# Up projection: weight sums on VectorE, first taps, history and tail copies on ScalarE

### What is the reference?

```python
def causal_dwconv(x, hist, w):
    K = w.shape[0]
    T = x.shape[1]
    xx = jnp.concatenate([hist.astype(x.dtype), x], axis=1)
    out = xx[:, 0:T] * w[0]
    for i in range(1, K):
        out = out + xx[:, i:i + T] * w[i]
    return out, xx[:, T:]
...
    h = x + mix @ w_out
    up = rmsnorm(h, norm_ffn_g) @ ffn_up
    up, new_hist_ffn = causal_dwconv(up, hist_ffn, ffn_conv_w)
    ga_f, gv_f = jnp.split(up, 2, axis=-1)
    out = h + (jax.nn.silu(ga_f) * gv_f) @ ffn_down
```

### What was edited?

Per pair, the four weight sums go from GpSimd to VectorE. The first tap of both rows goes from VectorE to ScalarE (a scaled copy), and the history and tail copies go from GpSimd to ScalarE. GpSimd has nothing left in the loop. The orders of VectorE's and ScalarE's loops are laid anew, and the counts that the semaphores wait for follow. Cut to that:

```diff
+
+        def later_after(n, q, k):
+
+            return 4 * n + 2 * (1 - q) + k
 
...
+                e.wait_ge(up_conv, later_after(n, 0, 2))
                 e.activation(facc[0], facc[0], ACT.Silu).then_inc(m_copy, 1)
+
+            def samples(q):
+                return fx[q][:, 2 + TP:ROW3].rearrange("p (b n) -> p b n", n=SEG3)
+
+            def history(n, q):
+                if n >= 1:
+                    e.wait_ge(up_conv, later_after(n - 1, q, 2))
+                    e.wait_ge(up_tail, 2 * n - q)
+                e.activation(samples(q)[:, :, 0:2], hist[:, 2 * n + q], ACT.Copy).then_inc(up_hist, 1)
+
+            def tails_of(n, q):
+                u = 2 * n + q
+                e.wait_ge(m_sum, sum_after(("c12", "c21")[q], n))
+                if q == 0:
+                    e.wait_ge(m_copy, copy_after("c11", n))
+                e.activation(tail[:, u, 0:2], fx[q][:, TP:TP + 2], ACT.Copy)
+                e.activation(tail[:, u, 2:18].rearrange("p (b k) -> p b k", k=2), samples(q)[:, :, 4:SEG3], ACT.Copy).then_inc(up_tail, 1)
+
+            def first_tap(n, q):
+                e.wait_ge(up_hist, 2 * n + 2 - q)
+                e.wait_ge(m_sum, sum_after(("c12", "c21")[q], n))
+                if q == 0:
+                    e.wait_ge(m_copy, copy_after("c11", n))
+                if n >= 1:
+                    e.wait_ge(up_act, n)
+                e.activation(facc[q], fx[q][:, 0:ROW3 - 2], ACT.Copy, scale=fw[:, 2 * n + q, 0:1]).then_inc(up_first, 1)
 
             def store_act(n):
                 e.wait_ge(up_act, n + 1)
                     high_w(4)
             high_w(5)
             c11_copy(0)
+            for q in (1, 0):
+                history(0, q)
             high_w(6)
             high_w(7)
             for n in range(1, PAIRS):
                 high_w(7 * n + 1)
+                first_tap(n - 1, 1)
+                tails_of(n - 1, 1)
                 high_w(7 * n + 2)
                 p1_copy(n)
+                first_tap(n - 1, 0)
+                tails_of(n - 1, 0)
                 high_w(7 * n + 3)
+                history(n, 1)
                 high_w(7 * n + 4)
                 high_w(7 * n + 5)
+                history(n, 0)
                 silu(n - 1)
                 high_w(7 * n + 6)
                 c11_copy(n)
                     e.wait_ge(m_mm, 7 * PAIRS - 1 + h)
                 e.activation(uhi[h][:, 0:n], raw_u[t % SLOTS][:, 0:n], ACT.Copy).then_inc(w_hi, 1)
 
+            first_tap(PAIRS - 1, 1)
+            tails_of(PAIRS - 1, 1)
             for t in range(2):
                 high_act(0, t)
+            first_tap(PAIRS - 1, 0)
+            tails_of(PAIRS - 1, 0)
             silu(PAIRS - 1)
             split_down(0, 0)
             for t in range(2, 6):
...
                 src = (W11, S2_[n % 2], W21, S1_, W12, W22[n % 2], S2_[n % 2])[r]
                 e.tensor_tensor(ulo[j % 2], src, uhi_f[j % 2], ALU.subtract).then_inc(m_lo, 1)
 
+            def weight_sum(n, s):
+
+                m = 4 * n
+                if s == 1:
+                    e.wait_ge(in21, 16 * (n + 1))
+                    e.wait_ge(in22[n % 2], 16 * (n // 2 + 1))
+                    if n >= 1:
+                        e.wait_ge(m_lo, 7 * (n - 1) + 4)
+                    out, a, b, op = S1_, W21, W22[n % 2], ALU.add
+                elif s == 2:
+                    e.wait_ge(in11, 16 * (n + 1))
+                    e.wait_ge(w_sum, m + 1)
+                    if n >= 2:
+                        e.wait_ge(m_lo, 7 * (n - 1))
+                    out, a, b, op = S2_[n % 2], S1_, W11, ALU.subtract
+                elif s == 3:
+                    e.wait_ge(w_sum, m + 1)
+                    out, a, b, op = W21, W11, W21, ALU.subtract
+                else:
+                    e.wait_ge(in12, 16 * (n + 1))
+                    e.wait_ge(w_sum, m + 2)
+                    e.wait_ge(m_lo, 7 * n + 2)
+                    out, a, b, op = S2_[n % 2], W12, S2_[n % 2], ALU.subtract
+                e.tensor_tensor(out, a, b, op).then_inc(w_sum, 1)
+
             e.tensor_copy(gain_f, gain[:, G_FFN:G_FFN + KC])
             low_w(0)
+            for s in (1, 2, 3):
+                weight_sum(0, s)
             low_w(1)
             h_sum(i, 1)
 
...
                 e.wait_ge(m_mm, 7 * n + 4)
                 e.wait_ge(m_sum, sum_after("u3", n))
                 if n >= 1:
-                    e.wait_ge(up_tail, 2 * n)
-                    e.wait_ge(up_conv, 6 * n)
+                    e.wait_ge(up_tail, 2 * n - 1)
                 else:
                     e.wait_ge(f_in, 32)
+                    for x in fx:
+                        e.memset(x[:, 0:2], 0.0)
                 second_half(fx[1], 4 * (n % 2) + 3, u3)
 
             def c21(n):
 
             def c12(n):
                 e.wait_ge(m_mm, 7 * n + 7)
+                if n >= 1:
+                    e.wait_ge(up_tail, 2 * n)
                 second_half(fx[0], 4 * (n % 2) + 3, u2)
 
             def tap(n, q, k):
-                x, u = fx[q], 2 * n + q
-                if k == 0:
-                    e.wait_ge(up_hist, 2 * n + 2 - q)
-                    e.wait_ge(m_sum, sum_after(("c12", "c21")[q], n))
-                    if q == 0:
-                        e.wait_ge(m_copy, copy_after("c11", n))
-                    if n >= 1:
-                        e.wait_ge(up_act, n)
-                    e.tensor_scalar(facc[q], x[:, 0:ROW3 - 2], fw[:, u, 0:1], None, ALU.mult).then_inc(up_conv, 1)
+                if k == 1:
+                    e.wait_ge(up_first, 2 * n + 2 - q)
                 else:
-                    e.wait_ge(up_conv, 6 * n + 3 * (1 - q) + k)
-                    e.scalar_tensor_tensor(out=facc[q], in0=x[:, k:ROW3 - 2 + k], scalar=fw[:, u, k:k + 1], in1=facc[q],
-                                           op0=ALU.mult, op1=ALU.add).then_inc(up_conv, 1)
+                    e.wait_ge(up_conv, later_after(n, q, 1))
+                e.scalar_tensor_tensor(out=facc[q], in0=fx[q][:, k:ROW3 - 2 + k], scalar=fw[:, 2 * n + q, k:k + 1], in1=facc[q],
+                                       op0=ALU.mult, op1=ALU.add).then_inc(up_conv, 1)
 
             def gated(n):
                 e.wait_ge(m_copy, copy_after("silu", n))
             for k in range(HALF_K):
                 low_x(5, k)
             low_w(5)
+            weight_sum(0, 4)
             c22(0)
             low_w(6)
+            weight_sum(1, 1)
             low_w(7)
+            weight_sum(1, 2)
             c21(0)
-            tap(0, 1, 0)
             for n in range(1, PAIRS):
                 low_w(7 * n + 1)
                 c12(n - 1)
+                weight_sum(n, 3)
+                low_w(7 * n + 2)
+                weight_sum(n, 4)
                 tap(n - 1, 1, 1)
-                low_w(7 * n + 2)
-                tap(n - 1, 1, 2)
-                tap(n - 1, 0, 0)
                 low_w(7 * n + 3)
                 add_u2(n)
-                tap(n - 1, 0, 1)
+                tap(n - 1, 1, 2)
                 low_w(7 * n + 4)
                 add_u3(n)
-                tap(n - 1, 0, 2)
+                tap(n - 1, 0, 1)
                 low_w(7 * n + 5)
                 c22(n)
+                tap(n - 1, 0, 2)
                 low_w(7 * n + 6)
+                if n + 1 < PAIRS:
+                    weight_sum(n + 1, 1)
                 gated(n - 1)
                 if n + 1 < PAIRS:
                     low_w(7 * n + 7)
+                    weight_sum(n + 1, 2)
                 c21(n)
-                tap(n, 1, 0)
 
             def low_act(part, t):
                 e.wait_ge(act_hi, FQ * part + t + 1)
...
-            def history(n, q):
-                if n == 0:
-                    e.wait_ge(f_in, 32)
-                    if q == 1:
-                        for x in fx:
-                            e.memset(x[:, 0:2], 0.0)
-                else:
-                    e.wait_ge(up_conv, 6 * n - 3 * q)
-                segs = fx[q][:, 2 + TP:ROW3].rearrange("p (b n) -> p b n", n=SEG3)
-                e.tensor_copy(segs[:, :, 0:2], hist[:, 2 * n + q]).then_inc(up_hist, 1)
-
-            def tails_of(n):
-                e.wait_ge(m_sum, sum_after("c12", n))
-                for q in (1, 0):
-                    u = 2 * n + q
-                    segs = fx[q][:, 2 + TP:ROW3].rearrange("p (b n) -> p b n", n=SEG3)
-                    e.tensor_copy(tail[:, u, 0:2], fx[q][:, TP:TP + 2])
-                    e.tensor_copy(tail[:, u, 2:18].rearrange("p (b k) -> p b k", k=2), segs[:, :, 4:SEG3]).then_inc(up_tail, 1)
-
-            for n in range(PAIRS):
-                if n > 0:
-                    tails_of(n - 1)
-                weight_sum(n, 4)
-                history(n, 1)
-                if n + 1 < PAIRS:
-                    weight_sum(n + 1, 1)
-                history(n, 0)
-                if n + 1 < PAIRS:
-                    weight_sum(n + 1, 2)
-                    weight_sum(n + 1, 3)
-            tails_of(PAIRS - 1)
```

(18 more changed lines are left out.)

### What does the profiler show before the change?

The page is one execution under the profiler, slowest core; times in us unless marked ns, Lnnn a source line. Parts: engine busy times, 40 slices in busy tenths (PEclk is TensorE's granted clock), DMA queues, the critical chain, the costliest instruction groups (busy, mean ns, idle before and its releaser), DMA issues.

```text
span 2961.7 us, 50555 instructions
## 1 busy us (share of the span) xinstructions
PE 2770.2 (94%) x20801; PEld 2683.9 (91%) x20801; DVE 1776.8 (60%) x2284; ACT 935.7 (32%) x1399; POOL 924.0 (31%) x625
## 2 busy tenths in 40 slices
PE   4999999997998898997699999999999989999999
PEld 4999999996887578997699999999999989999999
DVE  4345422225453562445999999999999973333332
ACT  3123222322145352222433333333333332222211
POOL 3000000000123010014777777777777730000000
PEclk8999999998798896998799999999999999999999
DMA  5523222223034003352223333323323362323233
GB/s 155 162 88 101 81 81 83 82 86 122 1 115 142 12 1 108 123 160 65 69 102 115 106 102 114 106 100 114 108 100 112 110 231 87 129 88 130 88 88 119
DMA packets 111374, 302.26 MB, mean 102 GB/s; under 512 B 13474, under 2 KB 36642, under 8 KB 108490
## 3 DMA queue, kind: packets, MB, share of 16 engines
q1 hardware_dynamic: 97490, 265.77, 27.4%
q10 hardware_dynamic: 13608, 33.67, 3.8%
q0 software_dynamic: 144, 1.11, 0.1%
HBM read 266.66 MB, written 38.04 MB: 103 GB/s over the span
## 4 chain that ended last, share of the span: by engine, by line
PE 40%; DVE 6%; issue 3%; DMA 1%; ACT 0%; DVEq 0%; SPq 0%; ACTq 0%
PE ps L754 40%; DVE arena L2384 4%; DVE u_lo L2304 2%; DMA arena<-in_w_dn 0%; DVE arena L2376 0%; DVE arena L2385 0%; DMA act_spill<-arena 0%; DVE act_lo L2444 0%; DVE u_lo L2450 0%; ACT u_hi L1812 0%; DVE arena L2373 0%; DVEq L2302 0%; DVE arena L2340 0%; ACT u_hi L1735 0%; SPq L733 0%
## 5 line engine op out<-in xcount | busy, mean ns | idle before, releaser
L754 PE MATMUL ps<-comb_hi,u_hi 128*128 128x272 f32 x2464 | 641.9, 292 | 30.2 <-POOL comb_lo L2611 23.3
L754 PE MATMUL ps<-comb_lo,u_hi 128*128 128x272 f32 x2464 | 637.8, 290 | 0.0
L2595 POOL TENSOR_TENSOR arena<-arena 128x1024 f32<-128x1024 f32 x176 | 520.7, 2969 | 0.0
L754 PEld LDWEIGHTS ps<-comb_hi,u_hi 128*128 128x128 f32 x2464 | 467.3, 190 | 37.4 <-POOL comb_lo L2611 24.7
L1845 DVE TENSOR_TENSOR w_lo<-w_whole,w_hi 128x1024 fp32r<-128x1024 f32 x146 | 183.7, 1260 | 514.4 <-ACT w_hi L1360 513.9
L754 PE MATMUL ps<-x_hi,w_hi 128*128 128x256 f32 (+1 forms) x2080 | 440.5, 293 | 38.4 <-DVE w_lo L1845 33.5
L754 PEld LDWEIGHTS ps<-comb_lo,u_hi 128*128 128x128 f32 x2464 | 469.2, 190 | 0.0
L1735 ACT ACTIVATE u_hi<-arena 128x1024 fp32r<-128x1024 f32 x308 | 321.0, 1055 | 456.0 <-PE ps L754 449.2
L2304 DVE TENSOR_TENSOR u_lo<-arena,u_hi 128x1024 fp32r<-128x1024 f32 x308 | 450.5, 1463 | 8.8 <-ACT u_hi L1735 2.8
L754 PE MATMUL ps<-x_lo,w_hi 128*128 128x256 f32 (+1 forms) x2080 | 431.5, 289 | 0.0
L754 PE MATMUL ps<-x_hi,w_lo 128*128 128x256 f32 (+1 forms) x2080 | 430.8, 289 | 0.0
(11 more groups left out here) (240 smaller groups left out, 3317.8 us busy)
## 6 DMA issues: line engine op xcount, KB each, us to landing
arena<-in_w_up SPq DMA_DIRECT2D x176, 512.0 KB, 4.2
w_whole<-in_w_proj SPq DMA_DIRECT2D x96, 512.0 KB, 3.7
arena<-in_w_dn SPq DMA_DIRECT2D x64, 384.0 KB, 3.1
arena<-in_w_dn SPq DMA_DIRECT2D x64, 320.0 KB, 2.8
w_whole<-in_w_o SPq DMA_DIRECT2D x32, 512.0 KB, 3.9
act_spill<-arena ACTq DMA_DIRECT2D x44, 272.0 KB, 2.1
arena<-act_spill SPq DMA_DIRECT2D x4, 2992.0 KB, 10.7
w_whole<-in_w1c SPq DMA_DIRECT2D x16, 512.0 KB, 3.4
```

The lines of the kernel that those rows point to most:

```text
L754: return e.matmul(out, lhsT, rhs, start=start, stop=stop, skip_group_check=True)
L2595: e.tensor_tensor(out, a, b, op).then_inc(w_sum, 1)
```

### How fast was the old version?

| what | before |
|---|---|
| median of 3 runs | 2967.59 us (2963.54 to 2973.05) |
| span of the profiled execution | 2961.7 us |
| PE busy, of the span | 2770.2 us (94%) |
| DVE busy | 1776.8 us (60%) |
| ACT busy | 935.7 us (32%) |
| POOL busy | 924.0 us (31%) |
| `low_w` on DVE, 308 times | 450.5 us, mean 1463 ns |
| weight sums on POOL, 176 times | 520.7 us, mean 2969 ns |
| later taps on DVE, 176 times | 295.8 us, mean 1681 ns |

### What was expected?

The prediction took VectorE's closed loop with ScalarE to bound the up projection: about 18 us work plus 5.4 us hand-overs, 23.4 us a pair, 1.25 more than before, 54 us over 43 pairs; 3020 us, range 2985 to 3040.

### Did it help?

The kernel now needs 1.6% more time.

The kernel became slower: 3016.14 us (median of 4 runs, 3009.95 to 3018.36) against 2970.32 us in the same comparison, a ratio of 1.0161 with a 95% interval of 1.014 to 1.0182. That is 45.8 us. The profiled execution has a span of 3015.5 us.

What follows compares the result with a forecast made beforehand.

Steps and rivals of the forecast that it cites:

- VectorE set the pace before: Up projection: VectorE busy 395.80 of 400 us, 22.1 us a pair; without GpSimd its work needs about 18 us.
- A weight sum on VectorE: Up projection: four weight sums move from GpSimd to VectorE at some 1.14 us each, 4.6 us a pair.
- Four hand-overs: Up projection: VectorE waits for ScalarE four times a pair, 1.95, 1.4, 1.2 and 0.9 us, together 5.4 us.
- TensorE has room for it: Up projection: TensorE alone needs about 21.1 us a pair, against a forecast step of about 23.4 us.
- 54 us over the stage: Up projection: 1.25 us more a pair than before, over 43 pairs, lengthens the stage by 54 us.
- the step before: Up projection: a pair in the kernel before takes 1526.02 - 1503.88 = 22.1 us.
- The way to the other side: Up projection: hand-overs fall into VectorE's waits for TensorE; 21.1 us a pair, near 2923 us; chance of faster 0.14.

### Why was the prediction right?

**The main cause.** The loop of a pair became 1.1 us longer because the new order makes VectorE and ScalarE wait for each other in turn four times a pair. Each of a pair's seven products needs its weights as a high part, made by ScalarE, and a low part, which VectorE makes from it. VectorE's four waits for a high part add up to 5.09 us of a step of 23.37 us, more than VectorE's work shrank, from 22.0 us a pair to 18.3. The step had been 22.23 us on average (889.16 us over 40 pairs). Over 43 steps the 1.14 us are 49.0; from the first to the last low part the stage did take 49.7 us more, and the median rose by 45.8. Three moves in the program order, with every instruction left on its engine, took the waits off the path and brought the kernel from 3016.14 to 2919.82 us, below the 2967.93 of before.

- *VectorE set the pace before, and would have had about 18 us of work a pair without GpSimd beside it.* Right. In 400 us of the changed kernel VectorE was busy for 313.43, or 18.3 us a pair, with four weight sums in it that GpSimd used to do. With GpSimd idle none of the 308 low-part subtractions took over 1227 ns; before, the slowest took 3014.
- *A weight sum on VectorE costs what the low-part subtraction of the same shape costs.* Right: 1219 ns each, 1.14 us from start to start. The Trainium skill, "VectorE: DVE Perf Modes", in the section on the TRN2 errata, gives (N + 151)/0.96 ns for an fp32 `tensor_tensor` add. By that, an estimate for 1024 elements is 1224 ns; the 1219 ns of this trace agree.
- *Four hand-overs cost 5.4 us a pair.* Right in sum and close one by one: forecast 1.95 (history, silu and a high part behind the gate row's last tap), 1.4 (history and a high part behind the value row's), 1.2 and 0.9 (a high part behind the third and the second weight sum); measured as idle time 1.80, 1.23, 1.21 and 0.85. With the 0.08 us by which two instructions with no wait between them overlap (1.22 us long, 1.14 from start to start), and which each wait takes away, the sum is 5.4. Moving the value row's history copy alone gave back 53.8 us of the 3016.14 (2962.39), moving silu and the gate row's history alone 80.8 (2935.33), moving the third weight sum alone, into the wait behind the second, 66.6 (2949.54). The hand-over behind the second sum was not moved by itself.
- *TensorE has room for it.* Right: it came to wait for high parts (47.7 us in all), with the clock granted at 1.00 in the middle of the stage before and after.
- *54 us over the stage.* A little too much: about 50. The term that was off is the step before, 22.14 us, taken from a single pair. The average over 40 pairs was 22.23, and 0.09 us over 43 pairs is 3.9 us of it. The forecast of 3020 us lies 3.9 us from the measured 3016.14, which is within what the executions of the changed kernel differ among themselves (3009.95 to 3018.36).
- *The way to the other side: VectorE gets ahead and the hand-overs fall into time in which it waits for TensorE, 2923 us.* It did not come about with this order. Each of the four chains begins with a VectorE instruction and ends at the next one, or the next but one, so by this order they lengthen VectorE's loop however far ahead it is. It is just what came about when other work was put in between: 2919.82 us, at 21.10 us a pair, with TensorE busy for 400 of 400 us.

### What carries over to other kernels?

When an engine is relieved, count its loop again with every place where it hands something to another engine and needs the answer in its very next instruction: those latencies add to its work, and a loop with slack on every engine (here VectorE was busy for 313 of 400 us and TensorE for 379) can still be the slower one. An in-order engine should do first what another engine waits for and later what nobody needs soon: moving a 0.22 us copy behind a high part gave back 54 us, because the copy waited for the very engine that waited for the high part. Such gains do not add up past the next limit: three moves worth 1.3, 1.9 and 1.7 us a pair gave 2.3 together, and then TensorE was full.

### What was not expected of the hardware?

ScalarE's first tap (a copy with a scale from a tensor, 128x560) took 753 ns on average, its silu on the same shape 658. In the changed kernel none of VectorE's four waits has a first tap ahead of it, so the difference lay off the path. And beside GpSimd's weight sums VectorE did not slow as a whole: in the stretch shown, operations with an input in PSUM kept their 0.43 us, and only one operation per weight sum, one with all its tensors in SBUF, was held up.
